# FFN products that read their moving operand in pairs 256 elements apart

## The diff under test

The moving operand of each FFN product is read in the order j, j + 256, j + 1, j + 257, and so on. For the weights of `ffn_w2` (512 columns) the two halves of the row lie 256 elements apart already. For `u` (256 tokens) `u_hi`, `u_lo` and the unsplit `u_raw` get a layout in which two tiles share 512 elements and a tile's two halves of 128 tokens lie 256 elements apart. PSUM is written contiguously, with the columns in paired order, and ScalarE's SiLU and VectorE's gate product and residual product read it with a step of two elements.

```diff
-        u_hi, u_lo = over("u_hi", "uT", [P, KT, T]), over("u_lo", "uT_lo", [P, KT, T])
+        u_hi, u_lo = over("u_hi", "uT", [P, KT // 2, 2, 2, P]), over("u_lo", "uT_lo", [P, KT // 2, 2, 2, P])
+        u_raw = uT_lo[:, :, :].rearrange("p (g b) (k j) -> p g b k j", b=2, k=2)
+        def u_tile(part, kt):
+            return part[:, kt // 2, :, kt % 2, :]
+        def u_moving(part, kt):
+            return part[:, kt // 2, :, kt % 2, :].rearrange("p a j -> p j a")
...
+        def moving_pairs(ap):
+            return ap.rearrange("p (a j) -> p j a", a=2)
+        def paired(ap):
+            return ap.rearrange("p (j a) -> p j a", a=2)
+        def in_order(ap):
+            return ap.rearrange("p (j a) -> p a j", a=2)
+        def halves2(ap):
+            return ap.rearrange("p (a j) -> p a j", a=2)
...
-                            y = PS[:, 4 + ft, half * T:(half + 1) * T]
-                            pe.matmul(y, hi, u_hi[:, kt, :], start=(i == 0), stop=False)
-                            pe.matmul(y, hi, u_lo[:, kt, :], start=False, stop=False)
-                            mm = pe.matmul(y, lo[:, kt, half, :], u_hi[:, kt, :], start=False, stop=(i == KT - 1))
+                            y = paired(PS[:, 4 + ft, half * T:(half + 1) * T])
+                            pe.matmul(y, hi, u_moving(u_hi, kt), start=(i == 0), stop=False)
+                            pe.matmul(y, hi, u_moving(u_lo, kt), start=False, stop=False)
+                            mm = pe.matmul(y, lo[:, kt, half, :], u_moving(u_hi, kt), start=False, stop=(i == KT - 1))
...
-                        y = PS[:, 2 * tt + hf, :]
-                        mm = pe.matmul(y, h_hi, his[ft][:, cols], start=(c == 0 and ft == 0), stop=False)
+                        y = paired(PS[:, 2 * tt + hf, :])
+                        mm = pe.matmul(y, h_hi, moving_pairs(his[ft][:, cols]), start=(c == 0 and ft == 0), stop=False)
...
-                        pe.matmul(y, h_hi, w_out_lo[slot][:, ft, cols], start=False, stop=False)
-                        mm = pe.matmul(y, h_lo, his[ft][:, cols], start=False, stop=(c == CHUNKS - 1 and ft == 1))
+                        pe.matmul(y, h_hi, moving_pairs(w_out_lo[slot][:, ft, cols]), start=False, stop=False)
+                        mm = pe.matmul(y, h_lo, moving_pairs(his[ft][:, cols]), start=False, stop=(c == CHUNKS - 1 and ft == 1))
...
-                v.tensor_tensor(ring[:, ft, :], silu_ring[:, ft, :], gate, ALU.mult
+                v.tensor_tensor(halves2(ring[:, ft, :]), halves2(silu_ring[:, ft, :]), in_order(gate), ALU.mult
...
-                    v.tensor_tensor(xn[:, tt, cols(hf)], PS[:, b, :], gate_bc[n % 2][:, cols(hf)], ALU.mult).then_inc(sem("y_read"), 1)
+                    y = halves2(PS[:, b, :]) if s == 1 else in_order(PS[:, b, :])
+                    v.tensor_tensor(halves2(xn[:, tt, cols(hf)]), y, halves2(gate_bc[n % 2][:, cols(hf)]), ALU.mult).then_inc(sem("y_read"), 1)
...
-                a.activation(silu_ring[:, ft, :], PS[:, 4 + (2 * ft if tile % 22 == 0 else ft), 0:T], ACT.Silu).then_inc(sem("silu_ready"), 1)
+                a.activation(halves2(silu_ring[:, ft, :]), in_order(PS[:, 4 + (2 * ft if tile % 22 == 0 else ft), 0:T]), ACT.Silu).then_inc(sem("silu_ready"), 1)
```

More of the change, by code:

```diff
@@ L573, in accumulator @@
                 def accumulator(ft, half):
-                    return PS[:, 4 + 2 * ft + half, 0:T]
+                    return paired(PS[:, 4 + 2 * ft + half, 0:T])
                 def high(ft, i):
@@ L579, in high @@
                         hi = w_in_hi[ft][:, U_ORDER[i], half, :]
-                        pe.matmul(accumulator(ft, half), hi, u_hi[:, U_ORDER[i], :], start=(i == 0), stop=False)
-                        pe.matmul(accumulator(ft, half), hi, u_lo[:, U_ORDER[i], :], start=False, stop=False)
+                        pe.matmul(accumulator(ft, half), hi, u_moving(u_hi, U_ORDER[i]), start=(i == 0), stop=False)
+                        pe.matmul(accumulator(ft, half), hi, u_moving(u_lo, U_ORDER[i]), start=False, stop=False)
                 def low(ft):
@@ L588, in low @@
                         for kt in range(KT):
-                            mm = pe.matmul(accumulator(ft, half), lo[:, kt, half, :], u_hi[:, kt, :], start=False, stop=(kt == KT - 1))
+                            mm = pe.matmul(accumulator(ft, half), lo[:, kt, half, :], u_moving(u_hi, kt), start=False, stop=(kt == KT - 1))
                     mm.then_inc(sem("ag_ready"), 1)
@@ L1106, in u_low @@
                     v.wait_ge(sem("uT_high_dve"), split * 4 + (j - 3))
-                v.tensor_tensor(u_lo[:, j, :], uT_lo[:, j, :], u_hi[:, j, :].bitcast(F32), ALU.subtract).then_inc(sem("uT_split"), 1)
+                v.tensor_tensor(u_tile(u_lo, j), u_tile(u_raw, j), u_tile(u_hi, j).bitcast(F32), ALU.subtract).then_inc(sem("uT_split"), 1)
             def evac_uT(s, turned, ab, split=None, between=None):
-                dst = uT if split is None else uT_lo
                 v.wait_ge(sem("mod_step"), ab * 3 + 1 if turned else 2)
@@ L1117, in evac_uT @@
                         v.wait_ge(sem("x_turned"), turned + (TURN_ORDER.index(j + 1) + 1))
-                    v.tensor_scalar(dst[:, j, :], PS[:, j // 2, (j % 2) * T:(j % 2 + 1) * T], mod_a[:, s, j:j + 1], mod_b[:, s, j:j + 1],
+                    dst = halves2(uT[:, j, :]) if split is None else u_tile(u_raw, j)
+                    v.tensor_scalar(dst, halves2(PS[:, j // 2, (j % 2) * T:(j % 2 + 1) * T]), mod_a[:, s, j:j + 1], mod_b[:, s, j:j + 1],
                                     ALU.mult, ALU.add).then_inc(sem("uT_dve"), 1)
@@ L1122, in evac_uT @@
                         v.wait_ge(sem("uT_dve"), turned // 2 + (j - 3))
-                        v.tensor_copy(u_hi[:, j, :], uT_lo[:, j, :]).then_inc(sem("uT_high_dve"), 1)
+                        v.tensor_copy(u_tile(u_hi, j), u_tile(u_raw, j)).then_inc(sem("uT_high_dve"), 1)
                         u_low(j, split)
@@ L1764, in evac_uT @@
                         a.wait_ge(sem("x_turned"), turned + (TURN_ORDER.index(j + 1) + 1))
-                    a.activation(dst[:, j, :], PS[:, j // 2, (j % 2) * T:(j % 2 + 1) * T], ACT.Identity, bias=mod_b[:, s, j:j + 1],
+                    dst = halves2(uT[:, j, :]) if split is None else u_tile(u_raw, j)
+                    a.activation(dst, halves2(PS[:, j // 2, (j % 2) * T:(j % 2 + 1) * T]), ACT.Identity, bias=mod_b[:, s, j:j + 1],
                                  scale=mod_a[:, s, j:j + 1]).then_inc(sem("uT_act"), 1)
@@ L1768, in evac_uT @@
                         a.wait_ge(sem("uT_act"), turned // 2 + (j + 1))
-                        a.activation(u_hi[:, j, :], uT_lo[:, j, :], ACT.Copy).then_inc(sem("uT_high_act"), 1)
+                        a.activation(u_tile(u_hi, j), u_tile(u_raw, j), ACT.Copy).then_inc(sem("uT_high_act"), 1)
             def normalise(l, s):
```

## The program it belongs to

```python
def _swiglu(u, w13, w2):
    a, g = jnp.split(u @ w13, 2, axis=-1)
    return (jax.nn.silu(a) * g) @ w2

for l in range(DEPTH):
    mod = (cs @ ada_w[l] + ada_b[l]).reshape(bn, N_SUB, 3, D_MODEL)
    shift, scale, gate = mod[:, :, 0, None], mod[:, :, 1, None], mod[:, :, 2, None]
    u = x * (1.0 + scale[:, 0]) + shift[:, 0]
    y = _swiglu(u, ffn_w13[l, 0], ffn_w2[l, 0])
    x = _layer_norm(ALPHA * x + 0.5 * gate[:, 0] * y, ln_g[l, 0], ln_b[l, 0])
    ...
    u = x * (1.0 + scale[:, 2]) + shift[:, 2]
    y = _swiglu(u, ffn_w13[l, 1], ffn_w2[l, 1])
    x = _layer_norm(ALPHA * x + 0.5 * gate[:, 2] * y, ln_g[l, 2], ln_b[l, 2])
```

## Where the time went without the edit

| what | value |
|---|---|
| median time of the kernel | 1099.53 us |
| the profiled execution: span | 1101.1 us |
| TensorE matmul busy (PE) | 1056.6 us, 96%, 6901 matmuls |
| TensorE weight load busy (PEld) | 927.4 us, 84% |
| VectorE busy (DVE) | 904.8 us, 82% |
| ScalarE busy (ACT) | 426.3 us, 39% |
| chain that ended last, by engine | PE 81%, DVE 10%, ACT 3%, DMA 2% |
| DMA, mean over the span | 228 GB/s |

### Profiler output for the unedited kernel

One profiled execution on the slowest core, in us unless ns is written; L12 is line 12 of the kernel. 1 busy time (PEld: TensorE's weight loads), 2 busy tenths in 40 slices (PEclk: granted clock), 3 DMA queues, 4 the chain that ended last, 5 costly groups with the idle time before them and its releaser, 6 DMA issues.

```text
span 1101.1 us, 17086 instructions
## 1 busy us (share of the span) xinstructions
PE 1056.6 (96%) x6901; PEld 927.4 (84%) x6901; DVE 904.8 (82%) x1519; ACT 426.3 (39%) x583; POOL 36.0 (3%) x56
## 2 busy tenths in 40 slices
PE   1999999999999999999999999999999999999997
PEld 1899989987865799999989989998787569999995
DVE  6798999978898898988878999888797688765564
ACT  0445333322453443334343543341246244433332
POOL 1000000003000000000000000000300000000000
PEclk9999999989999999999989999999999999999998
DMA  9889998952364688898866885997135247564640
GB/s 369 286 309 327 308 305 309 302 146 77 115 210 153 217 303 301 314 317 279 296 231 218 302 307 183 319 314 200 45 103 179 90 172 261 181 213 143 218 154 39
DMA packets 184585, 250.84 MB, mean 228 GB/s; under 512 B 25452, under 2 KB 133296, under 8 KB 183484
## 3 DMA queue, kind: packets, MB, share of 16 engines
q1 hardware_dynamic: 184508, 249.76, 66.6%
HBM read 248.69 MB, written 1.05 MB: 227 GB/s over the span
## 4 chain that ended last, share of the span: by engine, by line
PE 81%; DVE 10%; ACT 3%; DMA 2%; issue 2%; SPq 0%; POOL 0%; POOLq 0%; DVEq 0%; ACTq 0%
PE PS L619 12%; PE PS L620 12%; PE PS L618 12%; PE PS L737 8%; PE PS L642 6%; PE PS L646 6%; PE PS L645 6%; PE PS L963 2%; PE PS L744 2%; DMA xn<-in_ada_w_dram 2%; PE PS L553 2%; PE PS L580 2%; PE PS L581 1%; DVE w_in_lo L1145 1%; PE PS L589 1%
## 5 line engine op out<-in xcount | busy, mean ns | idle before, releaser
L620 PE MATMUL PS<-u_hi,w_in_lo 128*128 128x256 f32 x1280 | 359.9, 281 | 0.0
L619 PE MATMUL PS<-u_lo,w_in_hi 128*128 128x256 f32 x1280 | 359.1, 281 | 0.0
L618 PE MATMUL PS<-u_hi,w_in_hi 128*128 128x256 f32 x1280 | 358.8, 280 | 0.0
L618 PEld LDWEIGHTS PS<-u_hi,w_in_hi 128*128 128x128 f32 x1280 | 241.7, 189 | 1.8
L619 PEld LDWEIGHTS PS<-u_lo,w_in_hi 128*128 128x128 f32 x1280 | 240.4, 188 | 1.6
L620 PEld LDWEIGHTS PS<-u_hi,w_in_lo 128*128 128x128 f32 x1280 | 240.2, 188 | 0.0
L1145 DVE TENSOR_TENSOR w_in_lo<-w_in_ring,w_in_hi 128x2048 fp32r<-128x2048 f32 x88 | 201.3, 2289 | 28.8 <-ACT w_in_hi L1796 28.8
L1796 ACT ACTIVATE w_in_hi<-w_in_ring 128x2048 fp32r<-128x2048 f32 x88 | 167.9, 1913 | 4.8 <-DMA w_in_ring<-in_ffn_w_dram 4.8
L1789 ACT ACTIVATE arena<-PS 128x256 f32<-128x256 f32 x88 | 33.8, 385 | 291.8 <-PE PS L620 268.7
L642 PE MATMUL PS<-w_out_hi,h_parts 128*128 128x512 f32 x320 | 131.7, 412 | 2.7 <-DVE h_parts L1139 2.6
L1807 ACT ACTIVATE w_out_hi<-w_out_ring 128x1024 fp32r<-128x1024 f32 x80 | 80.5, 1055 | 130.5 <-PE PS L646 130.5
(11 more groups left out here) (323 smaller groups left out, 1286.7 us busy)
## 6 DMA issues: line engine op xcount, KB each, us to landing
w_in_ring<-in_ffn_w_dram SPq DMA_DIRECT2D x88, 1024.0 KB, 7.7
arena<-in_ada_w_dram SPq DMA_DIRECT2D x30, 2048.0 KB, 8.4
w_out_ring<-in_ffn_w_dram SPq DMA_DIRECT2D x44, 1024.0 KB, 6.6
w_in_ring<-in_w_in_dram SPq DMA_DIRECT2D x6, 1024.0 KB, 6.7
w_in_ring<-in_w_in_dram SPq DMA_DIRECT2D x10, 512.0 KB, 5.1
w_out_ring<-in_w_out_dram SPq DMA_DIRECT2D x4, 1024.0 KB, 9.0
w_in_ring<-in_w_in_dram SPq DMA_DIRECT2D x2, 2048.0 KB, 8.8
w_in_ring<-in_w_out_dram SPq DMA_DIRECT2D x4, 1024.0 KB, 6.1
```

Source lines behind the costliest of these rows:

```text
L618: pe.matmul(y, hi, u_hi[:, kt, :], start=(i == 0), stop=False)
L619: pe.matmul(y, hi, u_lo[:, kt, :], start=False, stop=False)
L620: mm = pe.matmul(y, lo[:, kt, half, :], u_hi[:, kt, :], start=False, stop=(i == KT - 1))
```

## Forecast, written ahead of the run

The prediction took TensorE's own matmul stream to bound the kernel where the change acts. Its sum was 1099.5 - 43 + 7 = 1063.5 us, given as 1064 us, range 1040 to 1130.

## Measured

New time over old: 0.9735, so faster.

The kernel takes 1072.14 us (median of 4 runs, 1071.02 to 1073.26) against 1100.16 us before: ratio 0.9735, 95% interval 0.9714 to 0.9756. That is 28.0 us less, 2.65%.

What follows compares the result with a forecast made beforehand.

Steps and rivals of the forecast that it cites:

- That TensorE bounds the kernel at the change: At the FFN products, TensorE's own matmul stream is the bound: PE has 81% of the chain of waits, VectorE 10%.
- The gross gain, 43 us: Over the FFN's 1.62 million matmul columns, 0.026 ns saved on each makes 43 us, all on the path.
- That a share of each column is lost, one cycle in sixteen: In plain-order FFN matmuls a column costs 0.443 ns against a 0.417 ns cycle, so 0.026 ns is lost.
- That the distance, 1,024 bytes, hides the lost cycle: In moving-operand reads, alternating between places 1,024 bytes apart can hide the cycle, if reading neighbouring 4-byte elements loses it.
- The term given back, 7 us: Added back in the sum; 5 to 8 us was reserved for modulation stretches with VectorE busy 28.16 of 30 us.
- That PSUM's readers grow by a tenth or more: SiLU's PSUM read (385 ns) and the gate product (417 ns) may grow so, costing a few us at most.
- The rival, that alternating costs the read more: In moving-operand reads, the lost cycle paid twice as often gives 1142.5 us, or more if each element paid; slower 0.30.

## Review

### Why the prediction was right in direction and size, and where its steps missed

**The main cause.** Reading the moving operand element by element in turn from two places makes a float32r matmul faster. With matmuls alone on the chip it takes 215.8 ns at 512 columns (places 256 or 512 elements apart) and 111.7 ns at 256 (4 to 256 apart), where plain order takes 227.0 and 120.5 ns. In the kernel the same pairs of times are 215.9 against 231.3 ns and 111.6 against 118.3 ns. Over 4,224 matmuls of 256 and 1,056 of 512 columns that is 44 us of TensorE's time; 28.0 us reached the kernel's time. With the first product alone paired the kernel took 1078.5 us against 1101.2, with the second alone 1087.5 us.

The Trainium skill (TensorE: Matmul & The Clock Gate, "Back-to-back issue gap") has N/2.4 + 2.5 ns for an isolated matmul of N columns at the higher clock, which makes an estimated 215.8 ns at 512 and 162.5 at 384. The trace agrees for the paired matmuls (215.8 and 162.5 ns), and the plain ones are 11 ns above it.

**That TensorE bounds the kernel at the change: right in three FFNs of four.** The prediction took the matmul stream for the bound everywhere and kept 5 to 8 us back for stretches where VectorE is nearly full. An FFN runs in 11 chunks, and by the rates ten of them should give up 10.1 us. In three FFNs they gave up 9.0, 7.3 and 9.4 us. In the first FFN they gave up 0.2 us: in one chunk VectorE had 17.17 us of work in 18.30 us before and after, and PE's 1.0 us less became a wait. With VectorE's modulation sums narrowed there the ten chunks fell from 176.6 to 169.0 us and the kernel from 1072.1 to 1064.4 us. Some 4 us of that FFN's loss have another cause, which the narrowed sums left as it was: its second chunk grew from 18.2 to 21.3 us, as its products ran 1.9 us ahead of before and the next weights landed only 0.2 us sooner; TensorE waited 2.6 us for VectorE, which had split these weights first, and the granted clock then fell to the 1.2 GHz level for seven matmuls.

**The gross gain, 43 us: right, at 44.** The term was worked out from the distance of starts and the cycle of the higher clock level. Its size came out, and the way to it did not, so the agreement is in part luck: a matmul of 256 columns gave up the 6.7 ns that the term has for it, one of 512 columns 15.4 where it has 13.5.

**That a share of each column is lost, one cycle in sixteen: wrong.** It was read from two sizes, 256 and 512 columns, as a straight line. Four sizes measured alone show a nearly fixed loss of plain order, 10.8 ns at 384 columns and 11.2 at 512; at 256 columns 8.8 ns of it are seen, above a floor of 111.7 ns that a paired matmul of 128 columns has too, and at 128 nothing. A line through two points can't tell a cost per column from a fixed cost over a floor. For the floor the Trainium skill (same page, "LDWEIGHTS (loading the stationary operand)") has P/1.2 ns for loading P columns of weights, an estimated 106.7 ns for 128. In the trace a load lasts 188 to 192 ns from start to end and overlaps the matmuls, and that it makes the floor was not tested here.

**That the distance, 1,024 bytes, hides the lost cycle: half right.** Two places do it, the distance doesn't matter. Pairs of `u` 128 elements apart ran the whole kernel in 1069.9 us, and alone on the chip every distance tried from 256 to 4 elements took 111.7 ns; at 2 elements, tried at 512 columns, nothing is gained (226.7 ns).

**The term given back, 7 us: too small.** 16 us of the 44 were not kept. The largest part is the first FFN, 9.9 us of its 10.1; the next is layer 1's first FFN with 2.8 us. This is the mis-sized term, 9 us short; with 1 us more of gross gain and a time before of 1100.2 us in place of 1099.5 it makes the 8.6 us between 1063.5 and 1072.1. The prediction reckoned that a stretch in which VectorE is busy 28.16 of 30 us can still give 6%. This is the step that failed: a chunk of the first FFN with the same share, 17.17 of 18.30 us, gave nothing, as TensorE waited there for what VectorE made. The data for it were in the trace of before: PE was already busy only 17.37 us of that chunk's 18.30.

**That PSUM's readers grow by a tenth or more: wrong.** SiLU took 385 ns and the gate product 417 ns, before and after, reading every second element. The wait for `h`'s parts grew from 2.6 to 11.2 us, more than the few us foreseen, but not because a read was slower: 7.9 us of it lie in the first FFN, 2.6 us behind the late weights and the rest, in eight waits, where VectorE was full. With the modulation sums narrowed only the first of these waits was left there, 2.4 us.

**The rival, that alternating costs the read more: not so here, but near.** With runs of 2 elements in place of single ones a matmul of 512 columns takes 340 ns, and one stream of 256 columns with a step of 2 takes about twice its time. The Trainium skill (SBUF — State Buffer, "Door 1: The DMA port swizzle") says that SBUF has lines of 16 bytes and that an access crossing to a new line pays. The steps of 2 and 4 elements (227 and 233 ns at 256 columns) pay; pairs 4 to 256 elements apart, which change lines at every element, take 111.7 ns and do not.

What stays open: why a plain matmul loses its 11 ns, why element-wise alternation saves it, and why in the kernel the plain matmul takes 231.3 ns at 512 columns and 118.3 at 256 but alone 227.0 and 120.5, while the paired one takes the same in both. At the 1.2 GHz level there is nothing to gain: there 256 columns take 213 ns and 512 columns 427 ns, plain and paired alike. The accesses of others do not explain the 231 ns: in the trace of before the matmuls of 512 columns during which no DMA ran take 231.5 ns, the others 231.2, and it is no different for VectorE.

### What to carry to other kernels

Where float32r matmuls of 256 or more moving columns run back to back, read the moving operand in pairs from its two halves and let the reader of PSUM put the order right; it needs no new layout, since the halves of one tile are far enough apart. Before counting such a gain, look in each stage for the engine that is second: where it is busy for all but about the gain of the stage's length, the gain can turn into a wait there, so look at each chunk and not at the mean of a stretch. A cost read from two sizes needs a third one before it is called a cost per column.

### What the runs showed of the hardware that was not expected

- A plain float32r matmul costs about 11 ns more than a paired one at 384 and 512 columns, 8.8 ns at 256 and nothing at 128; bfloat16 in plain order takes the paired time (216 ns at 512 columns).
- Pairs at any tried distance from 4 to 256 elements are alike at 256 columns (112 ns), and at 512 columns pairs 256 and 512 apart are alike (216 ns); 2 apart gains nothing (226.7 ns at 512 columns).
- Runs of 2, 4 and 8 elements from two places take 340, 250 and 243 ns at 512 columns, all slower than plain's 227 ns.
- ScalarE's and VectorE's reads of 128 x 256 from PSUM with a step of two float32 elements take the same time as without (385 and 417 ns).
- At the 1.2 GHz level of the granted clock plain and paired order take the same time: starts of 256 columns lie 213 ns apart in the first chunk of the kernel before and of the kernel after, and starts of 512 columns 427 ns apart in the first FFN's second chunk, paired in the kernel after and plain in the one with the first product alone paired.
- Behind waits of TensorE of 2.3 to 2.6 us at that place the granted clock fell to the 1.2 GHz level in three kernels; behind one of 2.4 us in a fourth, with `u`'s pairs 128 elements apart, it did not.
